# The low parts of attention's weight tiles made on VectorE in place of GpSimd

## What was changed

In the steps of the attention phase, GpSimd no longer makes the low parts. VectorE makes them inside `vector_events`, at the place in the order of `events(T)` at which ScalarE makes the high part. The function `weights_low` that it calls is unchanged: it waits for the high part, subtracts, and raises `w_lo_done`. What GpSimd keeps in the steps is copying the new rows of queries and keys and preparing the sample tables.

```diff
@@ vector_events @@
                     square_low(dve, x)
                 elif kind == "root":
                     leave_unit(dve, x)
+                elif kind == "weights" and T < STEPS:
+                    weights_low(dve, x)
@@
-        def pool_events(pool, T):
-            for kind, x in events(T):
-                if kind == "weights" and T < STEPS:
-                    weights_low(pool, x)
-
@@ pool_program @@
                 pool.memset(v_sb[g][:, :, :, HD:HD + 1], 1.0).then_inc(s["ones_set"], 1)
-            pool_events(pool, -1)
             for T in range(LAST):
                 for n in range(len(STAGES)):
                     if T == steps_of_stage(n)[0]:
                         keep_new(pool, n)
-                pool_events(pool, T)
                 if T == LAST_FILL:
                     sample_tables(pool)
```

## The program it belongs to

```python
h = rmsnorm(x, norm_gain) * (1 + scale[:, None]) + shift[:, None]
qa, ka, va, za, qb, fb, ib, zb, ga, gb = jnp.split(h @ w_in, cuts, axis=-1)
...
qa = rmsnorm(qa.reshape(shp), q_gain)      # 3 groups x 8 heads x 64
ka = rmsnorm(ka.reshape(shp), k_gain)
...
s = jnp.einsum('brnqhd,brnkhd->brnhqk', qb, kk) * ATTN_SCALE - slopes * dist   # window of 129 keys, stride 1, 4, 16
p = jnp.exp(s - m);  o = p @ v / l          # groups then joined by their softmax denominators
```

## Where the time went without the edit

| what | before |
|---|---|
| time, median of 3 runs | 804.66 us (801.06 to 805.32) |
| profiled execution, its own time | 804.3 us |
| span of the slowest core in it (core 6) | 802.5 us |
| spans of the eight cores | 789.5 to 802.5 us |
| PE / PEld busy | 716.8 us (89%) / 642.4 us (80%) |
| DVE busy | 336.2 us (42%), 782 instructions |
| ACT busy | 368.3 us (46%), 738 instructions |
| POOL busy | 230.1 us (29%), 157 instructions |

### Profiler output for the unedited kernel

How to read it: one execution, slowest core, us unless ns; L and a number is a source line. 1 busy time by engine, 2 the same in 40 slices (tenths; PEclk the granted TensorE clock), 3 DMA queues, 4 the chain that set the end, 5 groups by cost and what they waited for, 6 DMA issues and landing times. The chain is left out here.

```text
span 802.5 us, 16053 instructions; the slowest of 8 cores (789.5 to 802.5 us)
## 1 busy us (share of the span) xinstructions
PE 716.8 (89%) x6483; PEld 642.4 (80%) x6483; DVE 336.2 (42%) x782; ACT 368.3 (46%) x738; POOL 230.1 (29%) x157
## 2 busy tenths in 40 slices
PE   0678889999999989989999979999989898869798
PEld 0256678699899989988888879989879787759797
DVE  0258468100011143446968422333353443525574
ACT  1236657221211455644555344566656666335550
POOL 0303462211110832332434202232322323420233
PEclk9999999999999989999999989999999999989999
DMA  8864351373114665642324136345455556786861
GB/s 238 275 181 133 92 151 47 132 261 114 59 69 139 229 197 165 203 143 79 122 86 142 45 96 194 107 138 147 145 158 143 153 161 186 217 280 186 243 270 55
DMA packets 102481, 124.00 MB, mean 155 GB/s; under 512 B 27000, under 2 KB 76472, under 8 KB 102152
## 3 DMA queue, kind: packets, MB, share of 16 engines
q1 hardware_dynamic: 101832, 122.84, 49.9%
q10 hardware_dynamic: 576, 0.14, 0.1%
HBM read 98.47 MB, written 24.48 MB: 153 GB/s over the span
## 5 line engine op out<-in xcount | busy, mean ns | idle before, releaser
L1665 PE MATMUL attention_u<-h_hi,w_hi 128*128 128x264 f32 (+3 forms) x416 | 132.5, 318 | 11.3 <-POOL w_lo L2118 8.6
L1666 PE MATMUL attention_u<-h_lo,w_hi 128*128 128x264 f32 (+3 forms) x416 | 126.3, 304 | 0.0
L1667 PE MATMUL attention_u<-h_hi,w_lo 128*128 128x264 f32 (+3 forms) x416 | 126.1, 303 | 0.0
L2118 POOL TENSOR_TENSOR w_lo<-w_raw,w_hi 128x1024 fp32r<-128x1024 f32 x28 | 66.9, 2392 | 153.6 <-ACT w_hi L1834 153.6
L1665 PEld LDWEIGHTS attention_u<-h_hi,w_hi 128*128 128x128 f32 x416 | 81.2, 195 | 25.5 <-issue 17.6
L855 PE MATMUL hgrn_u<-h_hi,w_hi 128*128 128x344 f32 (+3 forms) x288 | 96.0, 333 | 0.0
L856 PE MATMUL hgrn_u<-h_lo,w_hi 128*128 128x344 f32 (+3 forms) x288 | 87.9, 305 | 0.0
L857 PE MATMUL hgrn_u<-h_hi,w_lo 128*128 128x344 f32 (+3 forms) x288 | 87.8, 305 | 0.0
L1666 PEld LDWEIGHTS attention_u<-h_lo,w_hi 128*128 128x128 f32 x416 | 81.4, 196 | 0.0
L1667 PEld LDWEIGHTS attention_u<-h_hi,w_lo 128*128 128x128 f32 x416 | 81.1, 195 | 0.0
L420 PE MATMUL project_acc<-h_hi,w_hi 128*128 128x416 f32 (+2 forms) x224 | 74.5, 333 | 0.0
(11 more groups left out here) (271 smaller groups left out, 1544.6 us busy)
## 6 DMA issues: line engine op xcount, KB each, us to landing
w_raw<-in_w_qkv SPq DMA_DIRECT2D x36, 512.0 KB, 4.4
project_x<-in_xT SPq DMA_DIRECT2D x8, 1032.0 KB, 8.5
project_before_h<-in_w_ada SPq DMA_DIRECT2D x4, 2048.0 KB, 18.0
w_raw<-in_w_g SPq DMA_DIRECT2D x16, 512.0 KB, 5.0
w_raw<-in_w_b SPq DMA_DIRECT2D x12, 512.0 KB, 4.1
scratch_i_rows<-project_parts SPq DMA_DIRECT2D x16, 256.0 KB, 2.7
project_w_gate<-in_w_ada SPq DMA_DIRECT2D x2, 2048.0 KB, 13.2
hgrn_past_v<-scratch_i_rows SPq DMA_DIRECT2D x16, 256.0 KB, 3.6
```

The lines of the kernel that those rows point to most:

```text
L1665: pe.matmul(to, w_hi[b][:, k, :], h_hi[:, k, c], start=(k == 0), stop=False)
L1666: pe.matmul(to, w_hi[b][:, k, :], h_lo[:, k, c], start=False, stop=False)
L1667: mm = pe.matmul(to, w_lo[b][:, k, :], h_hi[:, k, c], start=False, stop=(k == KD - 1))
L2118: pool.tensor_tensor(w_lo[b][:, :, :], w_raw[b][:, :, :], w_hi[b][:, :, :].bitcast(F32), ALU.subtract).then_inc(s["w_lo_done"], 1)
```

## Timing with the edit

Faster: a run takes 1.0% less time than it did.

| what | before | after |
|---|---|---|
| time, median of 4 runs | 804.99 us (801.06 to 806.49) | 794.16 us (793.28 to 796.9) |
| ratio after / before, 95% interval | | 0.9897 (0.9873 to 0.992) |
| span of the slowest core, profiled execution | 802.5 us | 791.7 us |
| from the first to the last product of attention's projection (L1665), core 6 | 478.9 to 742.7 us, 263.8 us | 478.1 to 731.4 us, 253.3 us |
| the same, mean of the eight cores | 261.0 us | 252.1 us |

The kernel is faster by 1.0%, with 0.8% to 1.3% in the interval: 8.3 us of 804.66 us by the ratio, 10.8 us by the medians. On the mean of the cores 8.9 us came out of the attention phase.

A forecast was written before the change was run, and what follows sets the result against it. TensorE was taken to bound the attention steps, busy about nine tenths of them. Gaining 6 us from shorter waits, less 1 us for later-leaving units, gave about 5 us net: 799.5 us, range 795.5 to 804.

The forecast's parts named there:

- Six waits, 1.16 us each, 6 us in all: Attention steps: TensorE's six waits for a weight tile's low part shorten by 1.16 us, 7.0 us at most, counted as 6.
- VectorE's new work mostly fits into its gaps: Attention steps: VectorE's 34 us of new subtractions mostly fit its 28 idle gaps, 52.2 us in all, before ScalarE's root.
- I subtract 1 us for units that leave later: Attention steps: where a subtraction doesn't fit, a unit leaves its PSUM bank later and TensorE waits; 1 us lost.

## Review

### Why the prediction had the direction and too small a size

**The main cause.** TensorE stood waiting for the low parts of a few weight tiles, and on VectorE each of these stands 1.2 us earlier. With only the four key tiles moved that TensorE waited for up to step 12, the kernel gained 5.0 us (ratio 0.9938, 0.9918 to 0.9958) of the 8.3 us that the whole change gained (ratio 0.9897). A step here runs from its first transpose of probabilities to that of the next; each of steps 2, 7 and 12, the ones with such a wait, fell from 14.0 to 12.9 us there, and to 12.8 us in the changed kernel. With sixteen others moved, for which nothing waited, no step up to 16 got shorter by more than 0.1 us. With only the last six low parts of the phase's steps moved the kernel gained 2.5 us (ratio 0.9969).

**"Six waits, 1.16 us each, 6 us in all": right for four of the six, and near in the sum.** The mean gain of the cores is 1.2 us before step 0 and 3.6 us in steps 2, 7 and 12, where four of the waits lay. The fifth, in step 17, gave less: a wait of mostly 1.14 us for the low part turned into one of 0.63 us for the leaving unit, and the step gained 0.4 to 0.7 us on the four cores that waited for nothing else in it. The sixth, in step 19, got shorter by 0.2 to 1.9 us on seven cores, where 1.1 to 4.3 us of it are left, and by all its 3.25 us on core 6. All that lies behind step 16's transposes gave 2.3 us, transfers included, so the sum of 7.1 us lies near the 6 us counted in part by luck.

**"VectorE's new work mostly fits into its gaps": right.** 34 us of subtractions came in, and VectorE's idle time ahead of the leaving units fell from 83.5 us (52.2 and 31.3) to 45.4 us (38.9 and 6.5) between 485 and 705 us on core 6. At the wait looked at, the subtraction is made while ScalarE computes the root of the unit before, and the unit leaves as it did, 2.4 us behind the low squares.

**"I subtract 1 us for units that leave later": the first step that failed.** No step up to 16 grew by it in the changed kernel, and with the sixteen uncritical tiles moved, where such a cost would have stood alone, steps grew by about 0.1 us at most. The term rested on 6.6 us in five waits of TensorE's weight load for the leaving unit. They were not further time on top of the waits for the low parts. The weight load and the product behind it, in the trace of before on core 6 (the wait before each in brackets):

```profile
575.71 0.19 PEld L1665 LDWEIGHTS attention_u<-h_hi,w_hi 128*128 128x128 f32 x1 [1.31 <-DVE attention_kT L1978]
```

```profile
575.74 0.36 PE L1665 MATMUL attention_u<-h_hi,w_hi 128*128 128x260 f32 x1 [1.13 <-POOL w_lo L2118]
```

Both stood still over the same time, 0.03 us apart, and so it is at all five loads. With the low parts earlier both kinds went at four of them, and the line fell from 6.6 to 0.8 us. The 0.8 us left are step 17's: there alone the leaving unit was a limit of its own, hidden until then beneath the longer wait for the low part. It did not leave later than before: VectorE began to write it 2.24 to 2.39 us behind the start of its low squares, by core, in both kernels.

**Left out of the sum: what GpSimd's operation does to VectorE.** This is the larger miss, 1.8 us on the mean of the cores in steps 9 and 14. There VectorE joins the three groups, and TensorE waits for it. In the kernel before, GpSimd's low part ran from 586.13 to 588.51 us, and VectorE's first product of the joining, 12 columns wide, took 0.82 us to 588.55 us in place of 0.17 us (core 6; about 0.65 us on the others). With only those two low parts moved, steps 9 and 14 fell to 10.35 us from 10.8 us on three cores and from 11.5 us or more on five; TensorE had never waited for either part. With a useless subtraction put on GpSimd at the same two places of the changed kernel, the product took 1.91 us, the steps 12.9 us or a little less in place of 10.35, and the kernel 799.87 and 800.11 us in place of 794.16. So GpSimd's operation beside the joining is the cause there, not the place of the low part. The profile of before had it in plain sight: a product of 12 columns at 549 ns on the mean of three, an addition of 256 columns at 1108 ns beside an equal one at 425 ns. That addition was held in a third joining, behind step 16, where three operations of VectorE took 2.3 to 2.5 us each; TensorE's wait for the rows of that joining did not get shorter for all that (1.63 us before, 2.38 us after on core 6), and whether those holds have a part in the 2.3 us gained behind step 16 is not shown.

The Trainium skill ("SBUF — State Buffer", section "Who interferes with whom") says that a VectorE instruction with two inputs in SBUF contends with a GpSimd instruction that reads SBUF, that whichever is second is blocked until the first ends, and that one with a single SBUF input outside VectorE's two-port modes is not touched. The trace agrees: 1.91 us for 0.17 with both inputs in SBUF, 0.49 us as always with one in PSUM, both inside the same operation of GpSimd. By this rule about 0.5 us in each of the two steps would have been in the sum, an estimate from the product's 0.65 us in place of 0.17 us.

**The clock made it larger.** On five of eight cores TensorE's clock stood at its lower level (0.50 of full for 3 us on core 0) behind a wait of 2.06 us for the joined rows, or of 2.23 us in one case, and the step took 11.54 us on core 0; on another core it stayed at 1.00 behind 2.05 us, and the step took 10.83 us. In the changed kernel, with the wait at 1.6 us, fifteen of the sixteen such steps (two on each core) took 10.34 to 10.37 us and one 11.07 us. Waits of one length can thus differ by 0.7 us in what they cost.

**The range.** 799.5 us was forecast, with 795.5 to 804. The median of 794.16 us lies 1.3 us below it, while the ratio applied to the 804.66 us of before gives 796.4 us, inside. The forecast's terms add to 6 - 1 = 5 us; with nothing to subtract, 7.1 us for the waits and 1.8 us from the joinings, the clock's part among them, the steps give 8.9 us.

### What to carry to other kernels

Price a faster operation by the few instances that something waits for: here 4 of 28 brought more than half, 16 brought nothing. Ask too what stands ready just behind such a wait: in step 17 a wait of 1.14 us gave only some 0.5 us, as the leaving unit came next. Before a float32 operation with two SBUF inputs stays on or goes to GpSimd, look at which VectorE operations with two SBUF inputs can begin inside it, and look for VectorE operations whose mean is far above that of equal ones, as the time they stand held is booked as busy. And read a wait of the weight load and a wait of its product at the same microsecond as one wait, not two.

### What was not expected of the hardware

- Moving GpSimd's unchanged operations about 1 us ahead cost 34 us (ratio 1.0422): 40 subtractions of VectorE went from 480 to 1297 ns on the mean, twenty of them held inside GpSimd's operations at about 2.1 us each, and TensorE waited 27.6 us for the subtractions in 15 places.
- VectorE's operation of 0.17 us ended 0.03 us behind GpSimd's, having been held for 1.74 us, while one with an input in PSUM ran beside the same GpSimd operation at full speed (0.49 us).
- A wait of TensorE of 2.06 us was followed by the lower clock level on one core and one of 2.05 us by the full clock on another; the step with the fall was 0.7 us longer.
